# Differential attention with its first map left unscaled, its row sums moved into the head's norm, and the norm's factors spread from columns

## The chip, the cores and the metric

The kernel runs on one core of a Trainium2 chip. The metric is the device time of one launch in microseconds; the time before is the median of three runs. TensorE (PE in the rows), VectorE (DVE), ScalarE (ACT), GpSimd (POOL) and the DMA queues each work through their own instructions in order and wait for one another by semaphores.

## The reference, cut to what matters

Two blocks of layers on 512 tokens of width 1024. The first block has two layers, each with three mixers side by side (mLSTM, differential attention, HGRN2), an output projection and a feed-forward part. The change touches the differential attention alone:

```python
def block(args):                       # one block of 128 queries, all 4 heads
    qi, bi = args
    s = jnp.einsum('bhcqd,bhckd->bhcqk', qi, kt)          # c: two maps
    s = jnp.where(mask, s, NEG_BIG)
    p = jax.nn.softmax(s, axis=-1)
    a = p[:, :, 0] - lam * p[:, :, 1]
    return jnp.einsum('bhqk,bhkv->bhqv', a, v)
...
o = rmsnorm(o, subln_g) * (1.0 - lambda_init)             # eps 1e-6, over 128 values
```

With the exponentials e0, e1 and their row sums s0, s1, the block's result is (e0 / s0 - lam e1 / s1) v. The norm after it divides by a root mean square, so a factor common to a row of its input changes the result only through the eps.

## The kernel before, in words

The whole activation stays in SBUF, channels on partitions, 512 tokens in the free dimension. Dense products read weights split in a rounded part and its remainder (three products each, L473 to L475). Every engine has a program of its own, written as generators that are stepped together: `mixers` weaves, for each layer, one line of work (mLSTM, the heads' norms, then heads 1 and 3) with a second one (the rest of the input projection, then heads 0 and 2 beside HGRN2 and the output projection). The weave fixes the order of the instructions on each engine. Heads 1 and 0 so run in step, and after them heads 3 and 2: two pairs per layer, two layers. In the trace the first pair lies at about 308 to 377 us and the second at 377 to 459 us in the first layer; the second layer has the same pattern 812 us later.

A head (`pe_heads`, `dve_heads`, `act_heads`) goes through four blocks of 128 queries; block `qb` has w = 128, 256, 384 or 512 keys. In each:

- TensorE writes the two maps' scores in two PSUM banks; VectorE takes each row's negated maximum (L1445); ScalarE takes the exponentials into `p0` and `p1` and their sums into the small tile `st` (L1507).
- VectorE takes the two reciprocals at once (L1450), multiplies the second by -lambda (L1453, one column), scales the first map by its reciprocal (L1454, w wide) and adds the scaled second map (L1456, w wide).
- TensorE transposes the result (L1390), ScalarE copies it to `at` (L1515), TensorE multiplies it with the values (L1396, seen under the helper's line L313).

At the head's end ScalarE squares the output (L1519), TensorE sums the squares into four columns (L1402), VectorE makes the mean (L1466), ScalarE its root (L1525), VectorE the reciprocal `col` (L1470). Then the four columns have to become a row on all partitions: VectorE writes four diagonal matrices into `at` (L1473, four instructions 128 wide), and TensorE multiplies them by ones in one product 512 wide (L1409); VectorE applies the result (L1479), ScalarE rounds it (L1530), VectorE makes the remainder (L1482), and the next head's first product waits for that.

`pe_post_norm`, elsewhere in the kernel, spreads four columns without a diagonal: each column, broadcast to 128 x 128, is the stationary operand, and the identity is the moving one (L505). Matmuls made by the helper `mm` all stand under L313; a float32 one leaves two weight loads and two matmuls in the trace.

Of the kernel before, what the change touches and what calls it, by code (L numbers as in the profile page):

```python
# [13 lines left out]
ALU = mybir.AluOpType  # L14
ACT = mybir.ActivationFunctionType
AX = mybir.AxisListType

P = 128
# [4 lines left out]
HD = 64  # L23
NB = T // P
# [204 lines left out]
class Kernel:  # L229
# [1117 lines left out]
    def pe_heads(self, l, n, banks):  # L1347
        pe, done, v, a = self.pe, self.dh_pe[n], self.dh_v[n], self.dh_a[n]
        bufs, cos, sin, rows = self.diff_parts()
        at, p0, p1 = bufs[3 * n:3 * n + 3]  # L1350
        s_banks, o_bank = [self.bank[b] for b in banks[0:2]], self.bank[banks[2]]

        pe.wait_ge(self.tile_read, self.tile_read[PHASES[f"in_ah{l}"].first + (5 if n else 9)])
        pe.wait_ge(self.d_v, self.d_v["lambda", l])
        for h in (n, n + 2):
            q_rot, k_rot, vt = [self.u[:, first + h, :] for first in (AQ, AK, AV)]
            if h > n:
                pe.wait_ge(v, v["mixed", l, h - 2])
            for k in range(2):
                self.mm(s_banks[k][:], self.sel[:, 4 * k + h, :], rows[0:16, :]).then_inc(done.tick("rstd", l, h, k), 1)  # L1360
            yield
            yield
            for k, u in enumerate((q_rot, k_rot)):
                pe.wait_ge(v, v["scaled", l, h, k])
                self.mm(s_banks[k][:], self.c(C_ROT_A), u).then_inc(done.tick("partner", l, h, k), 1)
            yield
            if h > n:
                pe.wait_ge(a, a["out", l, h - 2])
            for b in range(NB):
                last = pe.e.transpose(o_bank[:, b * P:b * P + P], vt[:, b * P:b * P + P], self.c(C_IDENT))  # L1370
            last.then_inc(done.tick("tokens", l, h), 1)
            yield
            for qb in range(NB):
                w = (qb + 1) * P
                pe.wait_ge(v, v["turned", l, h, 1])
                if qb:
                    pe.wait_ge(a, a["turned", l, h, qb - 1])
                for e, bank in enumerate(s_banks):
                    part = slice(e * HD, e * HD + HD)
                    self.mm(bank[:, 0:w], q_rot[part, qb * P:w], k_rot[part, 0:w], True, False)  # L1380
                for e, bank in enumerate(s_banks):
                    last = self.mm(bank[:, qb * P:w], self.ident16(), self.mask16(CAUSAL), False, True)
                last.then_inc(done.tick("scores", l, h, qb), 1)
                yield
                yield
                yield
                yield
                pe.wait_ge(v, v["weights", l, h, qb])
                for b in range(qb + 1):
                    last = pe.e.transpose(s_banks[0][:, b * P:b * P + P], p0[:, b * P:b * P + P], self.c(C_IDENT))  # L1390
                last.then_inc(done.tick("turned", l, h, qb), 1)
                yield
                yield
                pe.wait_ge(a, a["turned", l, h, qb])
                for b in range(qb + 1):
                    last = self.mm(o_bank[:, qb * P:w], vt[:, b * P:b * P + P], at[:, b * P:b * P + P], qb == 0 and b == 0, b == qb)  # L1396
                last.then_inc(done.tick("out", l, h, qb), 1)
                yield
            yield
            pe.wait_ge(a, a["square", l, h])  # L1400
            for b in range(NB):
                last = self.mm(s_banks[1][:, b:b + 1], p1[:, b * P:b * P + P], self.ones[:, 0:1], b == 0, b == NB - 1)  # L1402
            last.then_inc(done.tick("sums", l, h), 1)
            yield
            yield
            yield
            yield
            pe.wait_ge(v, v["diagonal", l, h])
            self.mm(s_banks[1][:], self.ones[:], at).then_inc(done.tick("spread", l, h), 1)  # L1409
            yield  # L1410
            yield

    def dve_heads(self, l, n, banks):
# [1 line left out]
        bufs, cos, sin, rows = self.diff_parts()  # L1415
        at, p0, p1 = bufs[3 * n:3 * n + 3]
        s_banks, o_bank = [self.bank[b] for b in banks[0:2]], self.bank[banks[2]]
        st = self.tiny[:, 40 + 8 * n:48 + 8 * n]
        for h in (n, n + 2):
            q_rot, k_rot = [self.u[:, first + h, :] for first in (AQ, AK)]  # L1420
            both = ((0, q_rot, R_QN, p0), (1, k_rot, R_KN, p1))
# [18 lines left out]
            for qb in range(NB):  # L1440
                w = (qb + 1) * P
                yield
                v.wait_ge(pe, pe["scores", l, h, qb])
                for e, bank in enumerate(s_banks):
                    last = v.e.tensor_reduce(st[:, e:e + 1], bank[:, 0:w], AX.X, ALU.max, negate=True)  # L1445
                last.then_inc(done.tick("tops", l, h, qb), 1)
                yield
                yield
                v.wait_ge(a, a["weights", l, h, qb])
                v.e.reciprocal(st[:, 4:6], st[:, 2:4]).then_inc(done.tick(), 1)  # L1450
                v.wait_ge(done, done.n)
                v.wait_ge(self.d_v, self.d_v["lambda", l])
                v.e.tensor_tensor(st[:, 6:7], st[:, 5:6], self.tiny[:, 37:38], ALU.mult).then_inc(done.tick(), 1)  # L1453
                v.e.tensor_scalar(p0[:, 0:w], p0[:, 0:w], st[:, 4:5], None, ALU.mult).then_inc(done.tick(), 1)  # L1454
                v.wait_ge(done, done.n)
                v.e.scalar_tensor_tensor(p0[:, 0:w], p1[:, 0:w], st[:, 6:7], p0[:, 0:w], ALU.mult, ALU.add  # L1456
                                         ).then_inc(done.tick("weights", l, h, qb), 1)
                yield
                yield
                yield  # L1460
                yield
            yield
            yield
            col = st[:, 0:4]
            v.wait_ge(pe, pe["sums", l, h])
            v.e.tensor_scalar(col, s_banks[1][:, 0:NB], 1.0 / (2 * HD), EPS, ALU.mult, ALU.add).then_inc(done.tick("mean", l, h), 1)  # L1466
            yield
            yield
            v.wait_ge(a, a["root", l, h])
            v.e.reciprocal(col, col).then_inc(done.tick(), 1)  # L1470
            v.wait_ge(done, done.n)
            for b in range(NB):
                last = v.e.tensor_scalar(at[:, b * P:b * P + P], self.c(C_IDENT), col[:, b:b + 1], None, ALU.mult)  # L1473
            last.then_inc(done.tick("diagonal", l, h), 1)
            yield
            yield
            v.wait_ge(pe, pe["spread", l, h])
# [7 lines left out]
    def act_heads(self, l, n, banks):  # L1485
# [1 line left out]
        bufs, cos, sin, rows = self.diff_parts()  # L1487
        at, p0, p1 = bufs[3 * n:3 * n + 3]
        s_banks, o_bank = [self.bank[b] for b in banks[0:2]], self.bank[banks[2]]
        st = self.tiny[:, 40 + 8 * n:48 + 8 * n]  # L1490
        for h in (n, n + 2):
            vt = self.u[:, AV + h, :]
            yield
            yield
            yield
            a.wait_ge(pe, pe["tokens", l, h])
            a.e.activation(vt, o_bank[:], ACT.Copy).then_inc(done.tick("tokens", l, h), 1)
            yield
            for qb in range(NB):
                w = (qb + 1) * P  # L1500
                yield
                yield
                a.wait_ge(v, v["tops", l, h, qb])
                if qb:
                    a.wait_ge(pe, pe["turned", l, h, qb - 1])
                for e, p in enumerate((p0, p1)):
                    last = a.e.activation(p[:, 0:w], s_banks[e][:, 0:w], ACT.Exp, bias=st[:, e:e + 1], accum_out=st[:, 2 + e:3 + e])  # L1507
                last.then_inc(done.tick("weights", l, h, qb), 1)
                yield
                yield  # L1510
                yield
                a.wait_ge(pe, pe["turned", l, h, qb])
                if qb:
                    a.wait_ge(pe, pe["out", l, h, qb - 1])
                a.e.activation(at[:, 0:w], s_banks[0][:, 0:w], ACT.Copy).then_inc(done.tick("turned", l, h, qb), 1)  # L1515
                yield
                yield
            a.wait_ge(pe, pe["out", l, h, NB - 1])
            a.e.activation(p1, o_bank[:], ACT.Square).then_inc(done.tick("square", l, h), 1)  # L1519
            a.e.activation(p0, o_bank[:], ACT.Copy).then_inc(done.tick("out", l, h), 1)  # L1520
            yield
            yield
            yield
            a.wait_ge(v, v["mean", l, h])
            a.e.activation(st[:, 0:4], st[:, 0:4], ACT.Sqrt).then_inc(done.tick("root", l, h), 1)  # L1525
            yield
            yield
            yield
            a.wait_ge(v, v["out", l, h])
            a.e.activation(self.mh[:, 2 + h, :], p0, ACT.Copy).then_inc(done.tick("mixed", l, h), 1)  # L1530
            yield
# [789 lines left out]
```

## Time and profile before

| | |
|---|---|
| median of three runs | 3775.18 us (3771.95 to 3777.56) |
| profiled execution, its own time | 3776.8 us |
| its span | 3775.5 us, 37038 instructions |
| TensorE busy | 3446.4 us, 91% of the span |
| VectorE busy | 1345.3 us, 36% |
| ScalarE busy | 1133.3 us, 30% |
| GpSimd busy | 1221.2 us, 32% |
| mean granted TensorE clock | 0.937 |

The profile is of one execution. The granted clock (PEclk) is given as a share of full speed: 1.00 is 2.4 GHz, 0.50 is 1.2 GHz, and a value between them is a stretch with both. A busy share averages over stages with different limits; what the heads are worth has to be read inside the two mixer stages.

### The profile page before, as it was taken

Reading aid. Unit: us, or ns where it says so; the run is one execution under the profiler, and the core shown is the slowest. Engines: PE = TensorE matmul, PEld = TensorE weight load, DVE = VectorE, ACT = ScalarE, POOL = GpSimd, SP = SyncE. Lnnn points to the kernel's source line nnn. Section 1 sums busy time; section 2 is a strip of 40 time slices with the busy share of each in tenths; the row PEclk is TensorE's granted clock in tenths of the full one; section 3 lists DMA queues with packets and bytes.
Section 4 is the critical chain, followed back from the end, with each engine's and each line's share of the span. In section 5 each row is a group of like instructions: output and inputs, shape, how many; then the busy total and the mean of one; then the engine's idle time right before and its main releaser. Section 6 shows DMA issues by size and latency. Waiting matters only on the chain.

```text
span 3775.5 us, 37038 instructions
## 1 busy us (share of the span) xinstructions
PE 3446.4 (91%) x15554; PEld 2738.6 (73%) x15554; DVE 1345.3 (36%) x2176; ACT 1133.3 (30%) x1553; POOL 1221.2 (32%) x300
## 2 busy tenths in 40 slices
PE   7887799998977999999998789998999988769999
PEld 5654588886744688888886678886888866647887
DVE  4436541324256431222125542124221254573122
ACT  2234332322234332332223232223222233422222
POOL 4210044443300243444442334433444431014442
PEclk9987799999978899999999899999999989779999
DMA  3210033232200133333332223333433332013332
GB/s 120 61 52 1 12 101 99 91 101 67 69 28 1 56 90 100 96 94 92 99 90 80 81 73 92 98 92 111 132 95 96 87 105 84 1 39 89 101 96 72
DMA packets 462182, 296.75 MB, mean 79 GB/s; under 512 B 14330, under 2 KB 454192, under 8 KB 462016
## 3 DMA queue, kind: packets, MB, share of 16 engines
q1 hardware_dynamic: 453664, 277.09, 25.2%
q10 hardware_dynamic: 8352, 17.30, 1.3%
q8 instruction: 122, 2.00, 0.2%
q14 instruction: 44, 0.36, 0.0%
HBM read 285.97 MB, written 8.39 MB: 78 GB/s over the span
## 4 chain that ended last, share of the span: by engine, by line
PE 82%; DVE 13%; ACT 3%; issue 1%; POOL 0%; SPq 0%; DMA 0%; ACTq 0%; DVEq 0%
PE bank L473 24%; PE bank L474 24%; PE bank L475 24%; PE bank L313 9%; DVE x L778 1%; DVE ta L776 1%; DVE ta L539 1%; DVE ta L1160 1%; DVE xl L801 1%; POOL wlo L413 0%; DVE qkv L1942 0%; DVE u L1456 0%; DVE ta L1939 0%; DVE scr L1697 0%; DVE sqacc L795 0%
## 5 line engine op out<-in xcount | busy, mean ns | idle before, releaser
L413 POOL TENSOR_TENSOR wlo<-raw,whi 128x2048 fp32r<-128x2048 f32 (+3 forms) x288 | 1208.8, 4198 | 2519.6 <-ACT whi L406 2519.6
L473 PE MATMUL bank<-xh,whi 128*128 128x512 f32 x2432 | 972.8, 400 | 68.5 <-DVE xl L801 37.6
L474 PE MATMUL bank<-xl,whi 128*128 128x512 f32 x2432 | 958.9, 394 | 0.0
L475 PE MATMUL bank<-xh,wlo 128*128 128x512 f32 x2432 | 958.3, 394 | 0.0
L406 ACT ACTIVATE whi<-raw 128x2048 fp32r<-128x2048 f32 (+3 forms) x288 | 503.4, 1748 | 685.0 <-PE bank L475 650.1
L473 PEld LDWEIGHTS bank<-xh,whi 128*128 128x128 f32 x2432 | 464.6, 191 | 184.9 <-POOL wlo L413 33.2
L475 PEld LDWEIGHTS bank<-xh,wlo 128*128 128x128 f32 x2432 | 463.8, 191 | 99.1
L474 PEld LDWEIGHTS bank<-xl,whi 128*128 128x128 f32 x2432 | 465.1, 191 | 93.3
L473 PE MATMUL bank<-ah,whi 128*128 128x512 f32 x1216 | 473.0, 389 | 0.0
L474 PE MATMUL bank<-al,whi 128*128 128x512 f32 x1216 | 473.0, 389 | 0.0
L475 PE MATMUL bank<-ah,wlo 128*128 128x512 f32 x1216 | 473.0, 389 | 0.0
L620 DVE TENSOR_TENSOR ta<-bank,rs 128x512 f32<-128x512 f32 x176 | 121.2, 691 | 618.6 <-PE bank L475 618.3
L475 PEld LDWEIGHTS bank<-ah,wlo 128*128 128x128 f32 x1216 | 228.3, 188 | 47.6
L474 PEld LDWEIGHTS bank<-al,whi 128*128 128x128 f32 x1216 | 228.3, 188 | 47.3
L473 PEld LDWEIGHTS bank<-ah,whi 128*128 128x128 f32 x1216 | 228.3, 188 | 47.2
L473 PE MATMUL bank<-mh,whi 128*128 128x512 f32 x496 | 198.2, 400 | 16.9 <-POOL wlo L413 10.7
L474 PE MATMUL bank<-ml,whi 128*128 128x512 f32 x496 | 196.4, 396 | 0.0
L475 PE MATMUL bank<-mh,wlo 128*128 128x512 f32 x496 | 196.2, 396 | 0.0
L739 ACT ACTIVATE ah<-ta 128x512 fp32r<-128x512 f32 x88 | 55.7, 633 | 444.7 <-DVE ta L624 444.7
L602 DVE TENSOR_TENSOR x<-bank,x 128x512 f32<-128x512 f32 x48 | 33.1, 690 | 308.5 <-PE bank L475 308.5
L736 ACT ACTIVATE tb<-ta 128x512 f32<-128x512 f32 x88 | 55.6, 632 | 240.6 <-DVE ta L620 240.6
L473 PEld LDWEIGHTS bank<-mh,whi 128*128 128x128 f32 x496 | 95.1, 192 | 39.9 <-POOL wlo L413 11.5
(339 smaller groups left out, 3043.6 us busy)
## 6 DMA issues: line engine op xcount, KB each, us to landing
raw<-in_ffn_w_gate SPq DMA_DIRECT2D x88, 512.0 KB, 4.0
raw<-in_ffn_w_up SPq DMA_DIRECT2D x88, 512.0 KB, 5.3
raw<-in_w_up SPq DMA_DIRECT2D x64, 512.0 KB, 4.8
raw<-in_w_down SPq DMA_DIRECT2D x64, 512.0 KB, 4.8
raw<-in_w_in SPq DMA_DIRECT2D x56, 512.0 KB, 4.8
raw<-in_ffn_w_down SPq DMA_DIRECT2D x64, 384.0 KB, 4.0
raw<-in_ffn_w_down SPq DMA_DIRECT2D x64, 320.0 KB, 3.5
raw<-in_w_out SPq DMA_DIRECT2D x16, 512.0 KB, 4.1
```

The lines of the kernel that those rows point to most:

```text
L313: return self.pe.e.matmul(out, lhsT, rhs, start=start, stop=stop, skip_group_check=True)
L406: a.e.activation(self.whi[slot][:, 0:n], self.raw[slot][:, 0:n], ACT.Copy).then_inc(self.hi_made.tick(u), 1)
L413: g.e.tensor_tensor(self.wlo[slot][:, 0:n], self.raw[slot][:, 0:n], self.whi[slot][:, 0:n].bitcast(F32), ALU.subtract).then_inc(self.lo_ma ...
L473: pe.e.matmul(bank, hi[:, at:at + P], xh, start=k == ks[0], stop=False)
L474: pe.e.matmul(bank, hi[:, at:at + P], xl, start=False, stop=False)
L475: last = pe.e.matmul(bank, lo[:, at:at + P], xh, start=False, stop=k == ks[-1])
L539: last = v.e.tensor_scalar(self.ta[0][:, b * P:b * P + P], self.c(C_IDENT), t[:, 8 + b:9 + b], None, ALU.mult)
L620: v.e.tensor_tensor(r[:], bank[:], self.rs[:], ALU.mult).then_inc(read, 1)
L736: a.e.activation(self.tb[0][:], self.ta[0][:], ACT.Silu).then_inc(self.part_a.tick("silu", u), 1)
L739: a.e.activation(self.ah[:, j, :], self.ta[1][:], ACT.Copy).then_inc(self.part_a.tick("hi", u), 1)
L776: v.e.scalar_tensor_tensor(t[:], f[:, j, :], self.gain(gain, j), self.bank[7][:], ALU.mult, ALU.mult).then_inc(self.part_v.tick(), 1)
L778: v.e.tensor_tensor(x, x, t[:], ALU.add).then_inc(self.part_v.tick("x", n, j), 1)
```

## The change

The first map is no longer scaled. Multiplying the block's result by s0 gives e0 - lam (s0 / s1) e1, so only the second map's factor is needed: one reciprocal of a column, then -lambda times it times s0. The four blocks' sums s0 are kept side by side in `first_sum`. At the head's end the norm takes them in: the mean square is multiplied by 1 / s0 squared, the eps is added, and after root and reciprocal the factor is multiplied by 1 / s0 once more. The factors are then spread as in `pe_post_norm`, by four products 128 wide with a broadcast column as stationary operand, and the four diagonals are gone. `first_sum` takes columns 56 to 63 of the small tile `tiny`.

```diff
 def pe_heads
-            pe.wait_ge(v, v["diagonal", l, h])
-            self.mm(s_banks[1][:], self.ones[:], at).then_inc(done.tick("spread", l, h), 1)
+            pe.wait_ge(v, v["factors", l, h])
+            for b in range(NB):
+                last = self.mm(s_banks[1][:, b * P:b * P + P], st[:, b:b + 1].to_broadcast([P, P]), self.c(C_IDENT), b == 0, b == NB - 1)
+            last.then_inc(done.tick("spread", l, h), 1)
 def dve_heads
                 v.wait_ge(a, a["weights", l, h, qb])
-                v.e.reciprocal(st[:, 4:6], st[:, 2:4]).then_inc(done.tick(), 1)
+                v.e.reciprocal(st[:, 5:6], st[:, 3:4]).then_inc(done.tick(), 1)
                 v.wait_ge(done, done.n)
                 v.wait_ge(self.d_v, self.d_v["lambda", l])
-                v.e.tensor_tensor(st[:, 6:7], st[:, 5:6], self.tiny[:, 37:38], ALU.mult).then_inc(done.tick(), 1)
-                v.e.tensor_scalar(p0[:, 0:w], p0[:, 0:w], st[:, 4:5], None, ALU.mult).then_inc(done.tick(), 1)
+                v.e.scalar_tensor_tensor(st[:, 6:7], st[:, 5:6], self.tiny[:, 37:38], first_sum[:, qb:qb + 1], ALU.mult, ALU.mult
+                                         ).then_inc(done.tick(), 1)
                 v.wait_ge(done, done.n)
...
-            col = st[:, 0:4]
+            col, square = st[:, 0:4], st[:, 4:8]
+            v.e.reciprocal(first_sum, first_sum).then_inc(done.tick(), 1)
+            v.wait_ge(done, done.n)
+            v.e.tensor_tensor(square, first_sum, first_sum, ALU.mult).then_inc(done.tick(), 1)
+            v.wait_ge(done, done.n)
             v.wait_ge(pe, pe["sums", l, h])
-            v.e.tensor_scalar(col, s_banks[1][:, 0:NB], 1.0 / (2 * HD), EPS, ALU.mult, ALU.add).then_inc(done.tick("mean", l, h), 1)
+            v.e.scalar_tensor_tensor(col, s_banks[1][:, 0:NB], 1.0 / (2 * HD), square, ALU.mult, ALU.mult).then_inc(done.tick(), 1)
+            v.wait_ge(done, done.n)
+            v.e.tensor_scalar(col, col, EPS, None, ALU.add).then_inc(done.tick("mean", l, h), 1)
...
             v.e.reciprocal(col, col).then_inc(done.tick(), 1)
             v.wait_ge(done, done.n)
-            for b in range(NB):
-                last = v.e.tensor_scalar(at[:, b * P:b * P + P], self.c(C_IDENT), col[:, b:b + 1], None, ALU.mult)
-            last.then_inc(done.tick("diagonal", l, h), 1)
+            v.e.tensor_tensor(col, col, first_sum, ALU.mult).then_inc(done.tick("factors", l, h), 1)
 def act_heads
-                for e, p in enumerate((p0, p1)):
-                    last = a.e.activation(p[:, 0:w], s_banks[e][:, 0:w], ACT.Exp, bias=st[:, e:e + 1], accum_out=st[:, 2 + e:3 + e])
+                for e, (p, total) in enumerate(((p0, first_sum[:, qb:qb + 1]), (p1, st[:, 3:4]))):
+                    last = a.e.activation(p[:, 0:w], s_banks[e][:, 0:w], ACT.Exp, bias=st[:, e:e + 1], accum_out=total)
```

## Rows read from the trace of the kernel before

**Rows 1.** The page: the chain that ended last, by engine.
```profile
PE 82%; DVE 13%; ACT 3%; issue 1%; POOL 0%; SPq 0%; DMA 0%; ACTq 0%; DVEq 0%
```

**Rows 2.** The chain over 306 to 444 us, by line.
```profile
by line: PE bank L313 32.7%; DVE u L1456 5.9%; DVE scr L1697 5.3%; issue 5.2%; DVE tiny L1445 5.2%; DVE u L1434 3.7%; DVE u L1436 3.5%; DVE u L1454 3.3%; DVE u L1438 3.1%; PE bank L1390 2.1%; ACT u L1507 2.0%; DVE tiny L1453 1.6%; PE bank L
```

**Rows 3.** Pieces of the chain: start us, us, what.
```profile
395.39 2.10 PE bank L313 x16
...
417.55 7.25 PE bank L313 x22
```

**Rows 4.** VectorE's groups by line and shape, columns as in the page's part 5.
```profile
L1456 DVE SCALAR_TENSOR_TENSOR u<-u,tiny 128x512 f32<-128x512 f32 x8 | 6.0, 752 | 0.3
...
L1453 DVE TENSOR_TENSOR tiny<-tiny 128x1 f32<-128x1 f32 x32 | 5.1, 159 | 1.1
...
L1454 DVE TENSOR_SCALAR u<-u,tiny 128x512 f32<-128x512 f32 x8 | 3.8, 480 | 0.0
...
L1456 DVE SCALAR_TENSOR_TENSOR u<-u,tiny 128x128 f32<-128x128 f32 x8 | 2.8, 351 | 0.3
...
L1454 DVE TENSOR_SCALAR u<-u,tiny 128x128 f32<-128x128 f32 x8 | 2.2, 280 | 0.0
```

**Rows 5.** VectorE in order of time, one block: start us, us, line, operation.
```profile
355.98 0.16 DVE L1450 RECIPROCAL tiny<-tiny 128x2 f32<-128x2 f32 x1
356.18 0.16 DVE L1453 TENSOR_TENSOR tiny<-tiny 128x1 f32<-128x1 f32 x1
356.25 0.48 DVE L1454 TENSOR_SCALAR u<-u,tiny 128x512 f32<-128x512 f32 x1
356.77 0.75 DVE L1456 SCALAR_TENSOR_TENSOR u<-u,tiny 128x512 f32<-128x512 f32 x1
```

**Rows 6.** Two blocks in order of time: ScalarE's last sum, VectorE's second reciprocal.
```profile
340.99 0.21 ACT L1507 ACTIVATION_READ_ACCUMULATOR u<-bank,tiny 128x1 f32 x1
...
341.37 0.16 DVE L1450 RECIPROCAL tiny<-tiny 128x2 f32<-128x2 f32 x1
428.72 0.21 ACT L1507 ACTIVATION_READ_ACCUMULATOR u<-bank,tiny 128x1 f32 x1
...
429.09 0.16 DVE L1450 RECIPROCAL tiny<-tiny 128x2 f32<-128x2 f32 x1
```

**Rows 7.** The end of the first pair of heads, in order of time.
```profile
370.11 0.16 DVE L1470 RECIPROCAL tiny<-tiny 128x4 f32<-128x4 f32 x1
370.30 0.87 DVE L1473 TENSOR_SCALAR u<-const,tiny 128x128 f32<-128x128 f32 x4
...
370.35 1.16 PE L313 MATMUL bank<-scr 64*128 64x128 f32 x16 [1.50 <-DVE scr L1697]
...
371.45 1.98 PE L313 MATMUL bank<-u,ones 128*128 128x512 f32 x4
...
372.76 0.74 DVE L1479 SCALAR_TENSOR_TENSOR u<-u,tiny,bank 128x512 f32<-128x512 f32 x1
```

**Rows 8.** Other products in order of time: three spreads at two clocks.
```profile
453.66 1.88 PE L313 MATMUL bank<-u,ones 128*128 128x512 f32 x4
...
2022.23 1.16 PE L313 MATMUL bank<-const,tiny 128*128 128x128 f32 x8 [0.70 <-DVE tiny L551]
...
3758.05 2.07 PE L313 MATMUL bank<-const,tiny 128*128 128x128 f32 x8 [0.70 <-DVE tiny L551]
```

**Rows 9.** Stretches: us, busy us by engine, PEclk, DMA share, GB/s.
```profile
366.00:378.00 12.00, 8.78 (x57) 5.44 (x58) 8.51 (x25) 6.41 (x11) 0.00 (x0) 1.00 0.00 1
414.00:418.00 4.00, 1.68 (x7) 0.71 (x8) 2.25 (x6) 1.65 (x4) 0.00 (x0) 0.75 0.00 0
418.00:422.00 4.00, 4.00 (x8) 1.21 (x7) 0.68 (x1) 0.25 (x1) 0.00 (x0) 0.50 0.00 0
446.00:454.00 8.00, 8.00 (x26) 6.73 (x26) 2.34 (x12) 0.41 (x2) 3.20 (x1) 0.53 0.39 131
454.00:462.00 8.00, 8.00 (x34) 6.01 (x33) 2.79 (x4) 1.26 (x2) 0.00 (x0) 1.00 0.00 0
```

More of the change, by code:

```diff
@@ L1351, in pe_heads @@
         s_banks, o_bank = [self.bank[b] for b in banks[0:2]], self.bank[banks[2]]
+        st = self.tiny[:, 40 + 8 * n:48 + 8 * n]
         pe.wait_ge(self.tile_read, self.tile_read[PHASES[f"in_ah{l}"].first + (5 if n else 9)])
@@ L1417, in dve_heads @@
         s_banks, o_bank = [self.bank[b] for b in banks[0:2]], self.bank[banks[2]]
-        st = self.tiny[:, 40 + 8 * n:48 + 8 * n]
+        st, first_sum = self.tiny[:, 40 + 8 * n:48 + 8 * n], self.tiny[:, 56 + 4 * n:60 + 4 * n]
         for h in (n, n + 2):
@@ L1489, in act_heads @@
         s_banks, o_bank = [self.bank[b] for b in banks[0:2]], self.bank[banks[2]]
-        st = self.tiny[:, 40 + 8 * n:48 + 8 * n]
+        st, first_sum = self.tiny[:, 40 + 8 * n:48 + 8 * n], self.tiny[:, 56 + 4 * n:60 + 4 * n]
         for h in (n, n + 2):
```

## The prediction

> **What bounds the kernel now.** I read the page first, for what the end hangs on. Over the whole span the chain of waits that ended last is 82% TensorE and only 13% VectorE [rows 1]: a change that mostly frees VectorE is worth something only in the stages where that 13% lies. So the next view is the same chain cut to one mixer stage, 306 to 444 us. There no engine rules: the chain hops between small products under L313, VectorE's work for HGRN2 (L1697) and the heads' lines L1445, L1456, L1434 to L1438; the line that the change deletes, L1454, holds 3.3% of those 138 us, 4.6 us, in fourteen pieces [rows 2]. Each of the two layers has the same fourteen. There are sixteen instructions of L1454 in a layer (4 heads, 4 blocks); the two that are missing are those of the second pair's first block, where the chain runs through 2.10 us of HGRN2 products on TensorE at 395.39 us while VectorE scales beside it [rows 3]. The third view, the instructions by shape, gives the prices, and the fourth, the order of time, shows what stands ahead of each.
>
> **The scaling of the first map.** L1454 takes 480 ns at 512 wide and 280 ns at 128 wide [rows 4]; the two shapes between lie on that line, 346 and 413 ns. It cannot be deducted whole. In one block [rows 5] the reciprocal starts at 355.98 us, L1453 at 356.18, L1454 at 356.25 and L1456 at 356.77. L1454 does not wait for L1453, so it starts 0.07 to 0.08 us behind it, inside its 0.16 us; L1456 starts 0.03 to 0.04 us after L1454 ends. From L1453's start to L1456's: 0.08 + 0.48 + 0.03 = 0.59 us. In its place comes one one-column scalar_tensor_tensor, which nothing overlaps because L1456 waits for it.
>
> No row shows that instruction so narrow. The two ends of L1456, 752 ns at 512 and 351 ns at 128 wide [rows 4], give 1.04 ns per column, and so 0.22 us at one column. A bound from below is the 159 ns of L1453, which has the same one-column operands but no scalar from memory [rows 4]; a bound from above is the whole 351 ns of the 128-wide form. I take 0.22 us, because the straight line of the same operation is the nearest. The new stretch is 0.22 + 0.03 = 0.25 us, and the saving is 0.08 + duration + 0.03 - 0.25, that is the duration of L1454 less 0.14 us: 0.14, 0.21, 0.27 and 0.34 us for the four widths. The reciprocal keeps its place and about its time with one column instead of two.
>
> These savings are counted only where the chain passes, and both heads of a pair stand in line on VectorE, so both count, if ScalarE has the second head's sums ready. Twice it hasn't [rows 6]: in the 384-wide block of the first pair the last sum ends at 341.20 us and the second reciprocal started at 341.37, so the first head can give at most 0.15 us; in the 512-wide block of the second pair the last sum ends at 428.93 and the reciprocal started at 429.09, at most 0.14. Per layer:
>
> - first pair: 2 x 0.14 + 2 x 0.21 + (0.15 + 0.27) + 2 x 0.34 = 1.80 us
> - second pair: 0 + 2 x 0.21 + 2 x 0.27 + (0.14 + 0.34) = 1.44 us
>
> together 3.24 us. The bounds of the small instruction act in twelve of these places: 12 x 0.06 = 0.7 us more, or 12 x 0.13 = 1.6 us less.
>
> [...]
>
> **The head's end.** VectorE's new reciprocal and square of the first sums stand ahead of the wait for the sums of squares, in an idle stretch; at nothing, and 0.4 us a head if that cover goes. The mean takes one more small instruction with a wait, 0.19 us. In the first pair it hides behind ScalarE's table load for the root, in the second behind TensorE's dense products. Then four L1473, 0.87 us together, give way to one multiplication of 0.16 us. In the first pair VectorE would so be free 1.2 us earlier, and the chain names it there. But I do not count it: the spread for the first of the two heads stands on TensorE behind HGRN2's sixteen small matmuls, 370.35 us plus 1.16, and started at 371.45 already, where L1473's first four were done at 371.17 [rows 7]. The new spread starts at the same moment and takes 1.16 us to its result at full clock [rows 8], so L1479 can start at about 372.65 instead of 372.76 [rows 7]: 0.1 us. The second head's L1479 stands behind the first's L1482 and follows it. If TensorE weren't late there, 1.2 us would be the gain; nothing here lets me expect it.
>
> In the second pair the spreads stand among dense products that are on the chain, so TensorE's own price counts. Two old spreads took 1.88 us [rows 8]. A new one is eight short matmuls, 1.16 us at full clock and 2.07 us at half [rows 8]; two in a row are 1.16 + 8 x 0.127 = 2.2 us (the step from (1.16 - 0.27) / 7), 0.3 us more. At half clock the two would take 4.1 us against 3.4 for the old ones, 0.7 more; from below, 0. I take 0.3: the stretch behind them is at clock 1.00 and TensorE is busy there for 8.00 of 8.00 us [rows 9], so it waits for nobody and the heads' last products (L1482) come in time.
>
> **Sum.** 3.24 + 0.1 - 0.3 = 3.04 us per layer, 6.1 us for two. Bounds: (3.24 + 0.7 + 0.1) x 2 = 8.1 us, and (3.24 - 1.6 - 0.7) x 2 = 1.9 us. Against the profiled execution's own 3776.8 us that makes 3770.7; that execution is 1.6 us over the median of the runs, so against 3775.18 I forecast 3769.1 us, 0.16% less. About 0.2%, 7.6 us, is what a measurement of this kernel can tell from no change. ScalarE's instructions, the DMAs and every wait on GpSimd stay as they are; the stage after is dense and bound by TensorE, so what the mixers give up is kept to the end.
>
> **Rivals.**
>
> *The clock takes half of it back.* TensorE's clock is 0.75 in 414 to 418 us and 0.50 in 418 to 422, and comes back only after TensorE has worked for some time [rows 9]; most savings lie ahead of such a slow stretch. If the clock rises at the same moment although the work starts earlier, more of the work is done at half speed and half of the saving goes: 3.0 us left, 3772.1 us. The Trainium skill, TensorE: Matmul & The Clock Gate (The HAM clock gate), says that the window on which the clock is decided runs freely and isn't restarted by the work, which would make this so in single places; the same rule lets other places gain, so over some nine slow stretches a layer I expect it to cancel. For the rival: the median runs spread over 5.6 us with no change at all.
>
> *The clock stays up once more.* The piece of 7.25 us at 417.55 [rows 3] runs mostly at 0.50 [rows 9]. The idle gaps of TensorE just ahead of it get shorter by 0.3 us twice. If that keeps the clock at 1.00, the piece takes about half, 3.6 us less per layer: 6.1 + 7.2 = 13.3 us, 3761.9. Against it: the clock is already down before the piece starts, and the gap itself stays.
>
> *Slower.* One mechanism: the shift makes the clock drop where it is up now. From 366 to 378 us it is at 1.00 with TensorE busy for 8.78 us [rows 9]. At half clock the same work takes up to 8.8 us more, per layer: 17.6 - 6.1 = 11.5 us over, 3786.7. It decides from 3.0 us lost per layer, and shows as slower than I can tell from no change from 6.8. Against it: both layers have the same pattern of the clock, and TensorE works just ahead of that stretch as before.
>
> *It changes nothing.* If VectorE's small instructions cost the 0.35 us and the spread runs at half clock, 1.9 us are left, 3773.3. That is the end of my own sum, not another case.
>
> **How the numbers follow.** My sum 0.60, half taken back 0.18, one more fast stretch 0.12, slower 0.07, something unseen that leaves no difference 0.03. The sum lies near the boundary of 7.6 us; its upper end with the runs' own spread passes it in about 0.22 of the 0.60. So faster by over 0.2%: 0.22 + 0.12 = 0.34; within 0.2%: 0.38 + 0.18 + 0.03 = 0.59; slower 0.07. The range goes from 3763 to 3775: it holds the sum with its bounds (3767.1 to 3773.3), widened by some 2 us for the runs' spread, and the halved case; the third and the fourth, 0.19, stay out.
>
> **What would show it.** In the profile after: 32 one-column scalar_tensor_tensors near 0.22 us and the wide addition of L1456 starting 0.45 us after the reciprocal at every width; no w-wide tensor_scalar on the heads' tiles and no diagonals; in the first pair's end the spread starting right behind the same HGRN2 matmuls, L1479 about as long after them as before; in the second pair's end two spreads of 2.2 us together. The mixer stage from its first score product to the first dense output product should be shorter by 3.3 us in each layer. I am wrong if that stage differs by much more or less while VectorE's steps are as said: then it is the clock, and the stretches of PEclk 0.50 must have moved or changed in number.

## The result, and the profile after

The changed kernel took 3762.04 us (median of 7 runs, 3758.86 to 3767.34) against 3775.18 us for the kernel before (7 runs, 3771.95 to 3777.95). The ratio is 0.9962 with a 95% interval of 0.9953 to 0.9972: 13.1 us faster, where 6.1 us were forecast. It lies 1 us under the lower end of the range, 3763.

The page of the kernel after: span, busy time, TensorE's clock in 40 slices, and the chain by engine.

```profile
span 3762.3 us, 37110 instructions
PE 3440.9 (91%) x15602; PEld 2736.4 (73%) x15602; DVE 1340.2 (36%) x2144; ACT 1133.7 (30%) x1553; POOL 1221.5 (32%) x300
PEclk9987799999977899999999899999999999879999
PE 82%; DVE 13%; ACT 3%; issue 1%; POOL 0%; SPq 0%; DMA 0%; ACTq 0%; DVEq 0%
```

The shares of the chain are those of before [rows 1]; on this page alone nothing seems to have happened. The change shows in the next view, the chain over one mixer stage, 303 to 441 us, by line.

```profile
by line: PE bank L313 38.8%; DVE u L1460 4.9%; DVE scr L1705 4.9%; DVE tiny L1448 4.8%; issue 4.6%; ACT u L1515 3.7%; DVE u L1437 3.7%; DVE u L1439 3.5%; DVE u L1441 3.1%; PE bank L1391 2.4%; DVE tiny L1457 2.0%; DVE scr L1692 1.7%; DVE scr
```

Against [rows 2]: the 3.3% of the old L1454 are gone, its one-column successor L1457 stands with 2.0%, and the wide addition is now L1460. TensorE's small products (L313) hold 38.8%; in the very window of [rows 2], 306 to 444 us, they hold 37.9%, where they held 32.7%. VectorE's groups by shape, and one 512-wide block in order of time:

```profile
L1457 DVE SCALAR_TENSOR_TENSOR tiny<-tiny 128x1 f32<-128x1 f32 x32 | 7.0, 219 | 1.1
...
L1460 DVE SCALAR_TENSOR_TENSOR u<-u,tiny 128x512 f32<-128x512 f32 x8 | 6.0, 752 | 0.3
...
L1454 DVE RECIPROCAL tiny<-tiny 128x1 f32<-128x1 f32 x32 | 5.1, 158 | 4.5 <-ACT u L1515 4.1
...
L1460 DVE SCALAR_TENSOR_TENSOR u<-u,tiny 128x128 f32<-128x128 f32 x8 | 2.8, 352 | 0.3
```

```profile
354.30 0.16 DVE L1454 RECIPROCAL tiny<-tiny 128x1 f32<-128x1 f32 x1
354.49 0.22 DVE L1457 SCALAR_TENSOR_TENSOR tiny<-tiny 128x1 f32<-128x1 f32 x1
354.75 0.75 DVE L1460 SCALAR_TENSOR_TENSOR u<-u,tiny 128x512 f32<-128x512 f32 x1
```

The new instruction takes 219 ns; the wide addition starts 354.75 - 354.30 = 0.45 us behind the reciprocal, where it was 0.79 us [rows 5]. So one 512-wide block of one head is 0.34 us shorter. The two blocks in which VectorE waits for ScalarE's last sum are there as before [rows 6], the reciprocal 0.03 to 0.04 us after the sum ends:

```profile
340.84 0.21 ACT L1515 ACTIVATION_READ_ACCUMULATOR u<-bank,tiny 128x1 f32 x1
...
341.09 0.16 DVE L1454 RECIPROCAL tiny<-tiny 128x1 f32<-128x1 f32 x1
...
425.82 0.21 ACT L1515 ACTIVATION_READ_ACCUMULATOR u<-bank,tiny 128x1 f32 x1
...
426.06 0.16 DVE L1454 RECIPROCAL tiny<-tiny 128x1 f32<-128x1 f32 x1
```

The end of the first pair, the answer to [rows 7], in order of time:

```profile
367.45 0.16 DVE L1480 RECIPROCAL tiny<-tiny 128x4 f32<-128x4 f32 x1
367.64 0.16 DVE L1482 TENSOR_TENSOR tiny<-tiny 128x4 f32<-128x4 f32 x1
...
367.69 1.16 PE L313 MATMUL bank<-scr 64*128 64x128 f32 x16 [1.50 <-DVE scr L1705]
...
368.79 2.05 PE L313 MATMUL bank<-const,tiny 128*128 128x128 f32 x16
...
369.98 0.75 DVE L1487 SCALAR_TENSOR_TENSOR u<-u,tiny,bank 128x512 f32<-128x512 f32 x1 [1.22 <-PE bank L313]
```

The spread stands behind the same sixteen HGRN2 products. From their start to the multiplication (L1487, before L1479) it is 2.29 us against 2.41: 0.12 us, forecast 0.1. Two spreads, sixteen short products, take 2.05 us here and 1.95 us in the second pair of layer 2, where 2.2 was forecast:

```profile
1256.62 1.95 PE L313 MATMUL bank<-const,tiny 128*128 128x128 f32 x16
```

**Where the 13 us are.** I cut both executions at VectorE's instructions. A mixer stage goes from the first rotary multiplication of a layer (L1434, now L1437) to the last pair's first L1479 (now L1487). The tail goes from the mean of the fourth norm (L534, 1319.80 us before, 1310.44 after) to the last post-norm factors (L551, 3757.82 and 3744.64); none of its code is touched. us:

```
                     before    after    less
layer 1's mixers     147.60   144.37    3.23
between the layers   664.74   664.64    0.10
layer 2's mixers     147.63   141.22    6.41
tail                2438.02  2434.20    3.82
```

Together 13.56 us; less the 0.38 us by which layer 1 begins later (307.11 and 307.49 us), they make the 13.2 us between the two spans. Layer 1 gives what was forecast for a layer. Layer 2, with the same code, gives twice that, and the tail gives 3.8 us for nothing. Cut at the ends that the prediction named, up to the first dense output product (443.76 us before and 440.96 after in layer 1, 1256.12 and 1247.05 in layer 2), the mixers give 3.18 and 6.11 us.

The two mixer stages as stretches: us, busy us of PE, PEld, DVE, ACT and POOL with their counts, PEclk, DMA share, GB/s. Layer 2 of before, then both layers of after:

```profile
1119.46:1267.09 147.63, 104.27 (x536) 68.55 (x535) 93.91 (x233) 60.69 (x136) 4.51 (x1) 0.77 0.02 8
```

```profile
307.49:451.86 144.37, 105.27 (x555) 69.95 (x554) 91.27 (x217) 60.74 (x136) 4.51 (x1) 0.74 0.02 8
1116.50:1257.72 141.22, 102.99 (x555) 68.30 (x554) 91.28 (x217) 60.56 (x136) 4.51 (x1) 0.76 0.03 8
```

After's two layers have the same 555 products and the same 91.3 us of VectorE. They differ in TensorE: 105.27 us at clock 0.74, 102.99 us at 0.76. That is 2.3 of the 3.15 us between them. The mean clock of a whole stage does not tell the gain, though: layer 2 went from 0.77 to 0.76 and became 6.4 us shorter. What counts is which work the slow stretches fall on.

Now layer 2 cut smaller. Each number is the lead won over before since the layer's first rotary multiplication, us; "block 2" to "block 4" is the wide addition of the pair's first head:

```
                        after    after    map_only  after_delay
                       layer 1  layer 2   layer 2    layer 2
first pair,  block 2     0.32     0.35      0.36       0.37
             block 3     0.80     0.82      0.84       0.84
             block 4     2.40     2.45      2.47       2.47
             end         3.16     3.22      2.72       3.22
second pair, rotary      3.15     3.21      2.35       1.89
             block 2     2.47     2.50     -0.51      -0.94
             block 3     2.95     1.53     -0.03      -1.91
             block 4     3.63     2.92      0.48      -0.50
             end         3.23     6.41      0.04       3.00
```

The path's sum foresaw 1.9 us for the first pair and 1.1 for the second. The first pair gave 3.2 in both layers, of which 1.6 came in one place, between blocks 3 and 4, where VectorE's shorter steps give 0.5 (0.13 us by the second head's block 3, which waits for ScalarE's sum, and 0.34 us by the first head's block 4). The second pair gave 0.1 in layer 1 and 3.2 in layer 2. So even in layer 1, whose total is as forecast, two errors cancel. What differs are the stretches of TensorE's clock, in layer 2 at 30 to 46, 80 to 100 and 118 to 146 us behind the rotary multiplication. Of before:

```profile
1149.46:1165.46 16.00, 10.47 (x50) 7.34 (x50) 7.82 (x18) 9.25 (x17) 0.00 (x0) 0.68 0.00 0
1199.46:1219.46 20.00, 12.35 (x96) 8.73 (x94) 16.22 (x45) 7.45 (x26) 0.00 (x0) 0.83 0.00 1
1237.46:1265.46 28.00, 20.53 (x72) 14.68 (x69) 13.16 (x34) 14.61 (x25) 4.51 (x1) 0.64 0.10 32
```

Of after:

```profile
1146.50:1162.50 16.00, 9.48 (x50) 6.57 (x50) 8.93 (x19) 10.58 (x21) 0.00 (x0) 0.68 0.00 0
1196.50:1216.50 20.00, 13.57 (x80) 9.65 (x80) 13.56 (x38) 6.96 (x25) 0.00 (x0) 0.71 0.00 0
1234.50:1262.50 28.00, 22.69 (x97) 17.80 (x98) 14.25 (x31) 14.17 (x23) 4.51 (x1) 0.76 0.12 38
```

In the first stretch the mean clock is 0.68 in both, but the slow part lies earlier over the work and fifty products take 1.0 us less. In the second the clock falls from 0.83 to 0.71, and the lead shrinks. In the third it rises from 0.64 to 0.76, and the lead grows by more than it had shrunk. The same sixteen products there, before and then after:

```profile
1247.78 3.78 PE L313 MATMUL bank<-u 128*128 128x128 f32 x16
```

```profile
1240.83 2.05 PE L313 MATMUL bank<-u 128*128 128x128 f32 x16
```

They run at half clock before (1.2 GHz) and at full clock after (2.4 GHz): 1.7 us from sixteen products that the change does not touch. In the kernel before, the clock fell behind a wait of TensorE for VectorE (1.18 us busy in the first of these two stretches) and was still down when the sixteen came. In the changed kernel it fell at the same place of the work (0.71 in 1234 to 1238 us) and was back before them (0.87 in 1238 to 1242). Of before:

```profile
1238.00:1242.00 4.00, 1.18 (x12) 0.86 (x10) 3.74 (x11) 3.48 (x9) 0.00 (x0) 1.00 0.00 0
1242.00:1246.00 4.00, 2.47 (x12) 1.44 (x10) 1.79 (x4) 3.08 (x5) 0.00 (x0) 0.51 0.01 4
```

### The profile page after: what moved, and what is told of

Same layout as the page of the kernel before. It is cut to its first block, busy times and chain, and to the rows that moved or that the text cites. A ratio compares the mean times of both kernels' runs of the same rounds, so it can differ in the third digit from the quotient of the medians.

```text
span 3762.3 us, 37110 instructions
## 1 busy us (share of the span) xinstructions
PE 3440.9 (91%) x15602; PEld 2736.4 (73%) x15602; DVE 1340.2 (36%) x2144; ACT 1133.7 (30%) x1553; POOL 1221.5 (32%) x300
## 4 chain that ended last, share of the span: by engine, by line
PE 82%; DVE 13%; ACT 3%; issue 1%; POOL 0%; SPq 0%; DMA 0%; ACTq 0%; DVEq 0%
PE bank L473 24%; PE bank L474 24%; PE bank L475 24%; PE bank L313 9%; DVE x L778 1%; DVE ta L776 1%; DVE ta L539 1%; DVE ta L1160 1%; DVE xl L801 1%; POOL wlo L413 0%; DVE qkv L1950 0%; DVE ta L1947 0%; DVE sqacc L795 0%; DVE scr L1705 0%; DVE tb L1948 0%
```

## The experiments

Two theories stood against each other; the expectations, written before each run, call them A and B. By the first (A), the change is worth its path on VectorE and the rest is chance of the runs. By the second (B), the further gain belongs to the change: the clock's stretches multiply what the path gives, so that the parts do not add up, and small additions elsewhere move the time by more than their length.

**The changed kernel and the kernel before once more**, without an edit.

> The changed kernel once more, for a second profile and a second ratio. Theory A (the saved work is worth 6.1 us, and a further 7 us is TensorE's clock, whose slow stretches fell better in single executions): the ratio lies nearer 0.998 than 0.996 and the second profile's clock pattern differs from the first. Theory B (the further 7 us belong to the change, whatever the clock's moment): 3760 to 3764 us again, ratio 0.996 to 0.997, and the second profile again loses 3 us in the first layer's mixers and about 6 in the second's.

> The kernel before as a candidate against itself, for a second profile. Both theories: ratio 1.000 within 0.001. Theory A expects a total of slow clock that differs by several us between its two profiles; theory B the same stretches in the same places of the work.

The changed kernel: 3759.41 us (5 runs, 3758.99 to 3763.37), ratio 0.9959 [0.9946, 0.9971], 17.5 us under the 3776.92 us of the kernel before in the same comparison (27 runs, 3771.43 to 3781.34). The kernel before against itself: 3776.8 us, 0.9998 [0.9989, 1.0007]. So the gain comes back, and is not the chance of a few runs. In a second profile layer 2's mixers took 141.20 us and the tail 2434.18, as in the first; layer 1's took 143.09, 1.3 us less at a mean clock of 0.77 instead of 0.74, by the same code. So theory B's forecast, 3 us in layer 1 and 6 in layer 2, held in layer 2 alone; layer 1 gave 4.4 us against the 147.53 of the kernel before in the same comparison. The second profile of the kernel before had mixers of 147.53 and 147.63 and a tail of 2434.61 us, 3.4 us less than its first. The same stretch of the tail, 1224 products, in the two profiles of the kernel before and in that of the changed one:

```profile
3095.54:3374.95 279.41, 219.59 (x1224) 161.74 (x1224) 155.53 (x275) 88.39 (x267) 35.42 (x10) 0.81 0.17 53
```

```profile
3093.55:3370.85 277.30, 217.16 (x1224) 159.59 (x1224) 155.27 (x275) 88.29 (x267) 35.43 (x10) 0.82 0.17 54
```

```profile
3084.54:3361.80 277.26, 216.98 (x1224) 159.29 (x1224) 155.22 (x276) 88.35 (x267) 35.47 (x10) 0.82 0.17 54
```

VectorE's and ScalarE's work is equal to 0.3 us; the 2.1 us stand in TensorE's products, at clock 0.81 and 0.82. So the tail has two lengths, 2434.2 and 2438 us, and the kernel before shows both. In all fourteen profiles of this study it is either 2434.0 to 2434.6 us (nine) or 2437.3 to 2438.1 us (five). The 3.8 us of the table above are therefore not all the change's. The runs of before point the same way: in one later comparison 8 lie at 3771.5 to 3773.9 us and 9 at 3775.1 to 3778.3; in another, of 21 runs, no such gap can be seen. Both profiles of the changed kernel as it is have the short tail.

**One part alone: the map unscaled, its sums taken up in the norm, the diagonals kept.**

```diff
-v.e.tensor_scalar(p0[:, 0:w], p0[:, 0:w], st[:, 4:5], None, ALU.mult)
+v.e.scalar_tensor_tensor(st[:, 6:7], st[:, 5:6], self.tiny[:, 37:38], first_sum[:, qb:qb + 1], ALU.mult, ALU.mult)
...
 v.e.reciprocal(col, col).then_inc(done.tick(), 1)
+v.e.tensor_tensor(col, col, first_sum, ALU.mult).then_inc(done.tick(), 1)
 for b in range(NB):
     last = v.e.tensor_scalar(at[:, b * P:b * P + P], self.c(C_IDENT), col[:, b:b + 1], None, ALU.mult)
```

> The first map unscaled and its sums in the norm, but the factors spread by diagonals as before. By my sum the blocks give 3.24 us per layer and the head's end 0.1 less than nothing, so 6.3 us: 3769 us; VectorE has 0.4 us more per head's end than before in the first pair. If the gain beyond 6 us comes with the map's part it is at 3762 to 3764 us; if the spread is what brings it, 3769.

3773.03 us (11 runs), ratio 0.9992 [0.9983, 1.0001]: neither the 3769 us of the sum nor the 3762 to 3764 of the other case. This part holds all the work that the change takes off VectorE in the blocks, and is worth 3.9 us by the medians, no difference by the interval. Layer 1's mixers took 143.05 us, 4.55 less than before; layer 2's 147.59, no less at all. The column of the table says where: 2.7 us won by the end of the first pair, gone by the second pair's second block. The same three stretches of this kernel:

```profile
1145.22:1161.22 16.00, 9.48 (x50) 6.57 (x50) 8.93 (x19) 10.57 (x21) 0.00 (x0) 0.68 0.00 0
1195.22:1215.22 20.00, 13.10 (x65) 9.08 (x66) 13.19 (x36) 6.18 (x23) 0.00 (x0) 0.57 0.00 1
1233.22:1261.22 28.00, 20.95 (x72) 14.70 (x69) 15.41 (x40) 14.61 (x25) 4.51 (x1) 0.58 0.10 33
```

The first is that of the changed kernel. In the second the clock is 0.57, where before has 0.83 and the changed kernel 0.71; in the third 0.58 against 0.64 and 0.76. Every saving on VectorE in the blocks is in place, and TensorE gives the time back at half clock. The tail of this profile is the long one, 2438.12 us.

**The other part alone: the spread from columns.**

```diff
-self.mm(s_banks[1][:], self.ones[:], at).then_inc(done.tick("spread", l, h), 1)
+for b in range(NB):
+    last = self.mm(s_banks[1][:, b * P:b * P + P], st[:, b:b + 1].to_broadcast([P, P]), self.c(C_IDENT), b == 0, b == NB - 1)
```

> Only the spread from columns; the first map scaled and normed as before. By my sum 0.1 us won in the first pair's end and 0.3 lost in the second's, per layer: 3775.6 us, no difference that can be told. If the rest of the gain comes from the spread (the chain named 1.75 us of diagonals per layer), 3768 to 3771 us.

3772.46 us (11 runs), 0.9992 [0.9982, 1.0001]. The mixers are 0.3 us longer in both layers (147.91 and 147.88): 0.11 and 0.17 us won by the end of the first pair, 0.42 lost in the second. The forecast was 0.1 and 0.3. Its profile has the short tail (2434.26 us), so its 4 us by the median don't come from the mixers: that execution took 3773.18 us, and the second profiled one of the kernel before, with the short tail too, 3773.07. So the parts' mixers give 4.5 and -0.6 us against the second profile of the kernel before, and the two together 10.9 (143.09 and 141.20): 7.0 us belong to neither part, and 6.6 of them lie in layer 2 (0.04 and -0.25 us by the parts, 6.43 together).

**A little work put back: fills of scratch on VectorE, once in each layer, after head 0's last remainder.** In the trace a fill takes 0.48 us, and the next starts 0.66 us after it began; so two are 1.3 us and four 2.6 us of the engine's time, more than the 1.0 and 2.0 us that I had put down for them.

```diff
+if h == 0:
+    for _ in range(2):
+        v.e.memset(self.ta[1][:], 0.0).then_inc(done.tick(), 1)
+        v.wait_ge(done, done.n)
```

> The changed kernel with 1.0 us put back on VectorE at one place of each layer: two fills of a scratch tile behind the first pair's last remainder, just ahead of the second pair. Theory A (every saved microsecond counts once): 2.0 us more than the changed kernel, 3761 to 3764 us. Theory B (the extra gain is TensorE's clock, which with 1.0 us less at this point keeps full speed in the second layer's second pair): the second layer's slow stretch that begins about 82 us after the heads' rotation becomes 17 us long again, as with the map alone, and the total is 5 to 8 us more, 3766 to 3768 us.

> The kernel before with 2.0 us of such fills at the same place in each layer. Theory A: 4.0 us more, 3781 us. Theory B: the slow stretches of the second pair move by whole steps against the work, so the total differs from 3781 by 3 us or more, to either side.

The changed kernel with the two fills: 3767.61 us (11 runs, 3766.0 to 3771.07), 0.9977 [0.9968, 0.9986]. In layer 2 the lead at the second pair's rotary is 1.3 us less than without them, which is the fills' own time; by block 2 it is 3.4 us less and the second stretch looks like map_only's:

```profile
1145.56:1161.56 16.00, 9.49 (x50) 6.58 (x50) 8.92 (x19) 10.56 (x21) 0.00 (x0) 0.68 0.00 0
1195.56:1215.56 20.00, 12.96 (x64) 8.94 (x64) 13.18 (x35) 6.17 (x23) 0.00 (x0) 0.57 0.00 0
1233.56:1261.56 28.00, 21.41 (x96) 15.83 (x95) 14.89 (x33) 15.01 (x26) 4.51 (x1) 0.76 0.11 37
```

A delay of 1.3 us became 3.4 us in layer 2, by a slow stretch that lasted through work that ran fast before. That is the second theory's mechanism, made by hand. In layer 1 the same fills left 144.58 us, 0.2 us more than the changed kernel's first profile and 1.5 more than its second. The kernel before with four fills: 3784.09 us (11 runs, 3780.26 to 3786.42) against 3777.05, 1.0018 [1.0009, 1.0028], mixers of 151.96 and 151.08 us, 4.4 and 3.5 us longer for the 2.6 us put in. That is 7.0 us in all for 5.3 us of fills: 3.1 us off the 3781 us of the expectation, as theory B asked, but only 1.7 us off once the fills are counted at their real length.

**TensorE kept busy while it waits.** In heads 1 and 3, ahead of the wait for a block's weights, products of a zero matrix are added to the open output bank, 10, 5, 18 and 8 of them by block. The result does not change and TensorE is less idle.

```diff
 if n:
+    pe.wait_ge(a, a["tokens", l, h])
+    for _ in range((10, 5, 18, 8)[qb]):
+        self.mm(o_bank[:], self.zero[:], self.half[:].rearrange("p a b -> p (a b)"), False, False)
```

> The changed kernel with TensorE kept at work: in heads 1 and 3, ahead of the wait for each block's weights, 10, 5, 18 and 8 products of a zero matrix, 512 wide in bfloat16, added to the output bank (they add nothing). Theory B: in the blocks where the clock fell while TensorE waited it stays at 1.00 for part of the 68 us that are slow in each layer's mixers; every microsecond at full clock saves up to half a microsecond of bound work, 5 to 20 us less than 3762. Theory A (clock of no weight): the products only delay, 3762 to 3770 us.

> The same with half as many zero products (5, 3, 9, 4). Theory B: between the changed kernel and the long one if the clock is kept by the share of time that TensorE works; no gain if the gaps stay too idle. Theory A: 3761 to 3766 us.

The long version: 3755.13 us (5 runs, 3754.18 to 3758.51), 0.9943 [0.993, 0.9955], the fastest kernel of this study. The short one, with half as many (5, 3, 9, 4): 3761.68 us, 0.9961 [0.9948, 0.9973], no different from the changed kernel. Its mixers took 141.32 and 141.29 us at clock 0.79: layer 1 as short as layer 2, and layer 2 no shorter than without the products. The same edit on the kernel before:

> The kernel before with the same zero products that kept TensorE at work in the changed kernel's long version. Theory B: with most slow stretches of the first pair gone, the mixers give back what the clock took, 8 us or more, and the distance to the changed kernel's long version in the second layer's mixers comes near the 3.0 us of the path, not the 6.4 us measured without. Theory A: no gain over 3777 us.

3759.33 us (5 runs, 3757.84 to 3759.7), 0.9957 [0.9945, 0.997]: zero work alone is worth as much to the old kernel as the whole change. Layer 2's mixers of this kernel, and then those of the changed kernel with the same products:

```profile
1111.98:1253.19 141.21, 110.84 (x610) 70.73 (x617) 94.09 (x232) 60.43 (x136) 4.52 (x1) 0.85 0.02 8
```

```profile
1107.15:1244.69 137.54, 110.66 (x637) 70.85 (x636) 91.23 (x217) 60.21 (x136) 4.51 (x1) 0.86 0.03 8
```

The clock is 0.85 and 0.86 instead of 0.77 and 0.76, and the mixers are 6.4 and 3.7 us shorter than without the products. Between these two kernels, at nearly the same clock, the change is worth 141.21 - 137.54 = 3.67 us in layer 2, near the 3.04 us of the path. Layer 1 does not agree so well. The same two kernels there:

```profile
306.52:447.65 141.13, 110.75 (x610) 70.70 (x617) 94.07 (x233) 60.42 (x136) 4.52 (x1) 0.85 0.03 8
```

```profile
307.42:442.42 135.00, 109.67 (x637) 69.28 (x637) 91.15 (x216) 60.21 (x136) 4.51 (x1) 0.87 0.03 9
```

That is 6.13 us. In the kernel kept_tick below, whose code is the same up to the end of layer 2's mixers, layer 1 took 138.06 us (3.07 us less than the 141.13) and layer 2 137.55 (3.66 less). So three of the four readings are 3.1 to 3.7 us and one is 6.1: the products make the clock's part smaller and do not remove it.

**A small shift ahead of the tail's dense products.** Two or fourteen of the same zero products (0.43 and 3.0 us) in the feed-forward, to see whether the tail's length goes by where the work stands against the clock.

```diff
+if name == "up10" and j == 0 and count == 8:
+    for _ in range(2):
+        self.mm(self.bank[2 * slot][:], self.zero[:], self.half[:].rearrange("p a b -> p (a b)"), False, False)
```

> The kernel before with two zero products (0.43 us) more on TensorE in the second layer's feed-forward part, where it is busy without a gap. Theory B2 (the part behind the second layer's mixers, the same code in both kernels, takes 3.8 us less when its first products stand early against the clock's steps, and the saved time moved the changed kernel there): most runs are 3.4 us faster than the kernel before, about 3773 us, although work was added, and the slower of the two groups into which its times fall is gone. Theory A: 0.4 us slower, 3777 us.

> The changed kernel with fourteen zero products (3.0 us) at that place. Theory B2: the part behind becomes the long one, 3.0 + 3.8 us more than the changed kernel, 3767 to 3769 us. Theory A: 3.0 us more, 3764 us.

> The long version of the kernel that keeps TensorE at work, with two zero products at that place too. Its part behind the mixers was the long one (2437.8 us). Theory B2: 3.4 us less than that version, 3751 to 3752 us. Theory A: 0.4 us more, 3755.6 us.

The kernel before with two products: 3772.77 us (11 runs, 3772.09 to 3775.75), 0.9995 [0.9986, 1.0004]. It has more work and no run above 3775.75, while the kernel before in the same comparison has 9 of 17 runs at 3775.1 to 3778.3; its profile has the short tail, 2434.20 us. Its layer 1, ahead of the added products, took 146.62 us instead of 147.5 to 147.6, by the same code. The two others missed. The changed kernel with fourteen products took 3764.66 us (7 runs, one of them at 3774.24), 0.9976 [0.9966, 0.9987], about the 3 us of the products more, and its tail stayed short (2434.47) where I expected the long one. The kept_long kernel with two took 3755.82 us (5 runs, 3750.53 to 3756.81), 0.9945 [0.9933, 0.9958], with a long tail in the profile (2437.34) where I expected the short one; two of its runs, 3750.53 and 3752.44, are about as short as expected, and neither was profiled. That the tail has two lengths is shown; which position gives which is not.

## Why the prediction was wrong

**What bounds the kernel, and VectorE's steps: right.** The small instruction was taken as 0.22 us and took 0.219. The stretch from reciprocal to addition became 0.45 us as said. The two blocks held by ScalarE are held as said. The sum over the blocks, 3.24 us a layer, can't be read off directly with the clock as it is; with the zero products in both kernels the whole change measured 3.67 us in layer 2 and 6.13 or 3.07 in layer 1 (before_kept to kept_long or kept_tick), against 3.04.

**The head's end: right in kind.** The first spread did stand behind HGRN2's products, and the 1.2 us that VectorE was free earlier gave nothing there: 0.12 us, alone 0.11 and 0.17, for 0.1. A further 0.3 us was won between the last block's addition and those products, which the sum did not have and the spread alone does not show. In the second pair the two spreads took 1.95 us for 2.2, and yet the spread alone lost 0.42 us there for the 0.3 forecast.

**The step that failed is the clock set at nothing**: "over some nine slow stretches a layer I expect it to cancel". It did not. In layer 2 it added 6.41 - 3.04 = 3.4 us. In layer 1 it added 1.3 us in the first pair (3.16 for 1.9) and took 1.0 in the second (0.1 for 1.1), which cancels only by accident: in the second profile of the same kernel that layer took 1.3 us less. And the clock reaches beyond the stage that changed, which the sum did not allow for at all: the tail's two lengths are 3.8 us apart, and the changed kernel had the short one in both its profiles, where before had each once. 6.1 us of the path, 3.4 us of layer 2 and up to 3.8 us of the tail are 13.3 us, for 13.1 measured. Of the tail's share only a part is the change's, if half of before's runs are on the short one; then some 2 us are left that I can't assign to a place. In the second comparison (17.5 us by the medians, 10.9 in the mixers) still more is left: there the profiled execution of the changed kernel, 3762.19 us, is 2.8 us over its own median, and what its shorter executions do otherwise no profile shows. The range hid part of this: its lower end, 3763, was called the sum's bound less some 2 us for the runs' spread, but it stands 4.1 us under that bound, 3767.1.

The Trainium skill, TensorE: Matmul & The Clock Gate (The HAM clock gate), puts the penalty of the clock's ramp at under 1% of a typical kernel's span and advises against fitting a count of slow products. No run here measures the whole penalty; what the zero products won from the kernel before, 15.8 us, is 0.4% of its span and so within that figure. But 0.4% is over twice the 6.1 us that I was forecasting: a rule that lets a term be neglected in the total doesn't let it be neglected in a difference.

**The rivals.** "The clock stays up once more" forecast 3761.9 us, and 3762.04 was measured, but not by its mechanism. It put 3.6 us a layer at the piece of 7.25 us [rows 3]. In layer 2 that piece of the chain went from 7.27 to 6.49 us, 0.8 us, and in layer 1 from 7.25 to 7.18. The first line is of before, the second of after (start us, us, what):

```profile
1229.88 7.27 PE bank L313 x22
```

```profile
1225.12 6.49 PE bank L313 x22
```

The clock rose mostly elsewhere, in the last stretch and in layer 2 alone. "The clock takes half of it back" is what map_only does, in layer 2 and there wholly. "Slower" did not come: the stretch in which the first pair ends kept its clock. The chance on the clock as a whole was 0.37 of 1, and the two rivals that had it were drawn one at a time; the profile shows both at once.

**What of the list showed it.** The last sentence of the prediction was the test: the mixers should be 3.3 us shorter in each layer, else it is the clock. Layer 2 is 6.4 us shorter (6.1 at the prediction's own ends), with every step of VectorE as said.

## What to carry to other kernels

Where TensorE's clock goes up and down within a stage, the sum of the path gives a change's own worth, and the clock can double it or take it all; a part that measures nothing alone may be worth its whole path together with the next, so parts that take work off the path shouldn't be judged one by one. Before shortening such a stage further, try filling TensorE's waits with products of zeros: here that gave the old kernel as much as the whole change, for a few lines, but half as many gave the changed kernel nothing that the medians show. And a kernel whose unchanged part shows two lengths needs several profiles on both sides before a difference of a few us is assigned.

## What the runs showed that I had not expected

- The two parts are worth 3.9 and 4.5 us by their medians in one comparison, neither clear of no difference, and together 17.5 us.
- 1.3 us of delay on the path grew to 3.4 us within 22 us, through one slow stretch that went on (clock 0.57 for 0.71).
- Code that no edit touches, 2434 us long, took 3.8 us more or less in executions of the same kernel; 1224 equal products took 219.59 or 217.16 us.
- Forty-one zero products in each of two heads lift the mean clock of the old kernel's mixer stage from 0.77 to 0.85 and shorten it by 6.4 us; half as many change nothing that the medians show on the changed kernel. The Trainium skill, TensorE: Matmul & The Clock Gate (HAM oscillation), describes a thin matmul in which the wait behind each short burst sets the clock back and the next burst starts slow. The trace agrees in kind: the clock fell from 1.00 to 0.51 behind a wait of TensorE, and the sixteen products after it took 3.78 us instead of 2.05.
